# One remainder to 512 bytes for the operands of a layer's products, and bias rows stored once

## The chip, the cores and the metric

The kernel runs on one core of a Trainium2 chip. Times are device microseconds (us) of one execution. TensorE (PE) multiplies, VectorE (DVE), ScalarE (ACT) and GpSimd (POOL) do the rest, SyncE (SP) issues most transfers. PEld is PE's loading of weights, the operand that stays in the array during one product; the other operand, 512 columns at most, moves through it.

## What is computed

One layer of a decoder on x of 2,048 tokens by 1,024, all in float32:

```python
h = layer_norm(x, ln0_g, ln0_b)
qa, ka, va, qb, kb, vb, gate = split(h @ w_in)            # 1024 -> 4096 columns
ya = dilated_mixture(qa, ka, va, rel_bias)                # 8 heads of 64
yb = stick_breaking(qb, kb, vb)                           # 8 heads of 64
y = concat(ya, yb) * silu(gate)
out = layer_norm(ALPHA * h + y @ w_out + b_out, ln_g, ln_b)
```

The dilated mixture runs three windows (dilation 1, 4 and 16) of 128 steps back. In each, a block of 128 queries meets the previous block of 128 keys and its own, and to each logit a bias is added that depends on the head and on the distance alone: `bias[q, j] = rel_bias[bucket(distance), head]`, with `distance = (128 + q - j) * dilation`, and a very negative number outside the window.

## The kernel before

**Precision.** Most products are made of three: each operand is split into a high part and a rest (`_hi`, `_lo`), and hi x hi, hi x lo and lo x hi are added. A product of 128 x 128 weights with 128 x 512 moving values is one matmul with its weight load.

**Stages.** The *front* (`front_phase`, to 502.79 us) normalises x, transposes it on PE with the tile `ident`, splits it into `h_hi`, `h_lo` (four pieces of 512 tokens) and projects 20 tiles of 128 columns: `products` (L398) issues 24 matmuls a group, 20 x 4 groups, the weights being `w_hi`, `w_lo`, the moving operand a piece of h. The *stick stage* (`stick_phase`, to about 1154 us) runs in steps: scores `z_ps` (L1044, L1045: weights `qb_hi`, `qb_lo`, moving `kb_both`), transposition of the stick weights `W` (L1055, moving operand `ident`), values `o_ps` (L1069, L1071: weights `dv`, moving `WT_hi`, `WT_lo`), and between them, dealt out step by step by the planner `deal`, the remaining 12 tiles of the projection (`proj_a`, L1086: weights `wa_hi`, `wa_lo`, moving h). Its first 24 projection matmuls run by themselves, ahead of the first step. DVE scans (L1166) and takes the low parts (L1174). The *dilated stage* (`dilated_phase`, to about 1456 us) runs in steps with lags: scores `s_ps` (L1447, L1448), DVE's minima with the bias (L1556), ACT's exponential (L1509), transposition of `prob` (L1456), DVE's copy (L1566), values `oa_ps` (L1475: weights `PT`, moving `va`). Heads are taken in pairs; the even head's keys and queries lie in the former places of `h_hi0`, `h_lo0`, `h_hi1`, the odd head's in tiles of their own; the reordered queries for dilation 16 of all heads lie in the place of `h_hi1`. The *output stage* (`output_phase`) multiplies by `w_out` (L1911: weights y, moving `wo`), adds the residual and normalises, in 16 blocks of 128 tokens of 48 matmuls. Of the eight pieces of w_out the first two lie in the place of `h_hi0` (the profile calls them h_hi), six in `wo_hi`, `wo_lo`. The first three blocks run ahead, beside the last merge of the dilated stage.

**Bias.** PE makes the bias rows from `onehot` and `rel_bias`: 3 dilations x 8 heads x 384 values, value `u` for distance 255 - u. POOL (L366 to L378) stores them in `toe_row_d`, loads each pair of rows 128 times, one copy per partition (L372, 12 loads into the places of x), stores these copies in `toe_d` of 3 x 8 x 128 x 384 (L376, 12 stores), and waits between the steps. `load_wa` for the first of the later weights (L283) waits on SP until the copies are stored, since it reuses the places of x. In the dilated stage `load_bias` (L741 to L745, three transfers for each head, issued a head ahead) reads from `toe_d` the skewed band in which partition q starts 383 values behind partition q - 1, so that column j holds the bias of query q and key j. DVE adds it forwards (`in1=bias[...][:, c, (2 - nk) * P:2 * P]`, L1556).

**Places in SBUF.** Tiles are placed one behind the other as declared, in multiples of 32 bytes, and freed with their stage. `ident` starts at byte 16,512 of each partition. From the declared sizes follow the remainders of the start addresses to 512; slices of these tiles start at multiples of 512 bytes behind them, except for the strided ones of the dilated scores:

| tiles | address of the first | remainder |
|---|---|---|
| ident | 16,512 | 128 |
| h_hi, h_lo (all eight), and what later lies in the first three | 17,216 | 320 |
| front: w_hi, w_lo | 185,440 | 96 |
| stick: W, WT_hi, WT_lo, wa, qb, kb_both | 90,944 | 320 |
| stick: dv | 127,616 | 128 |
| dilated: va, keys and queries of odd heads, ordered copies for dilation 4, PT, prob | 127,616 | 128 |
| output: wo_hi, wo_lo, y_hi, y_lo, y3 | 121,472 | 128 |

Of the kernel before, what the change touches and what calls it, by code (L numbers as in the profile page):

```python
# [50 lines left out]
def bucket_onehot():  # L51
# [4 lines left out]
    for c, dil in enumerate(DILATIONS):  # L56
        for u in range(TOE):
            delta = 2 * P - 1 - u
            if 0 <= delta <= BAND:
                dist = delta * dil  # L60
                if dist < max_exact:
                    b = dist
                else:
                    n = np.float32(dist)
                    b = max_exact + int(np.float32(np.log(n / np.float32(max_exact))
                                                   / np.log(MAX_DISTANCE / max_exact)
                                                   * (N_BUCKETS - max_exact)))
                    b = min(b, N_BUCKETS - 1)
                oh[b, c, u] = 1.0
            else:  # L70
                oh[N_BUCKETS, c, u] = 1.0
# [48 lines left out]
def front_phase(nc, block, x, w_tiles, ln_g, ln_b, rel_bias, onehot, toe_d, qk_hi_d, qk_lo_d, gate_d, va_d, dv_d,  # L120
                vend_d, wa_d, h_d, toe_moves, ident, mv, rstd, h_hi, h_lo):
# [7 lines left out]
    toe_sent, toe_spread, toe_stored = toe_moves  # L129
# [35 lines left out]
    with ExitStack() as stack:  # L165
# [7 lines left out]
        rb = m.sb("rb", [N_BUCKETS + 1, HEADS])  # L173
        w_raw = m.sb("w_raw", [P, KD, P])
# [21 lines left out]
        toe_row_d = nc.dram_tensor("toe_row_d", [3, HEADS, TOE], F32)  # L196
# [71 lines left out]
        def _(sp):  # L268
# [12 lines left out]
            def load_wa(a):  # L281
                if a == 0:
                    sp.wait_ge(toe_stored, 16 * 12)  # L283
# [57 lines left out]
        def _(pool):  # L341
# [23 lines left out]
            for c in range(3):  # L365
                pool.dma_start(toe_row_d[c], x_sb[3 + c][0:HEADS, 0:TOE]).then_inc(toe_sent, 16)  # L366
            pool.wait_ge(toe_sent, 16 * 3)
            PAIRED = [(c, h) for c in range(3) for h in range(0, HEADS, 2)]
            for first_of in range(0, len(PAIRED), X_SLOTS):
                some = PAIRED[first_of:first_of + X_SLOTS]  # L370
                for i, (c, h) in enumerate(some):
                    pool.dma_start(x_sb[i][:, 0:2 * TOE], toe_row_d[c, h:h + 2, :].rearrange("h u -> (h u)")  # L372
                                   .partition_broadcast(P)).then_inc(toe_spread, 16)
                pool.wait_ge(toe_spread, 16 * (first_of + len(some)))
                for i, (c, h) in enumerate(some):
                    pool.dma_start(toe_d[c, h:h + 2, :, :].rearrange("h p u -> p h u"),  # L376
                                   x_sb[i][:, 0:2 * TOE].rearrange("p (h u) -> p h u", h=2)).then_inc(toe_stored, 16)
                pool.wait_ge(toe_stored, 16 * (first_of + len(some)))  # L378
# [305 lines left out]
class HeadTiles:  # L684
# [56 lines left out]
    def load_bias(self, sp, toe_d, head, par):  # L741
        for c in range(3):
            flat = toe_d[c, bass.ds(head, 1), :, :].rearrange("o a b -> o (a b)")
            band = flat[:, P - 1:P - 1 + P * (TOE - 1)].rearrange("o (i u) -> (o i) u", u=TOE - 1)
            sp.dma_start(self.bias[par][:, c, :], band[:, 0:2 * P]).then_inc(self.bias_loaded[par], 16)  # L745


def stick_phase(nc, block, front, heads, a_stored, y_stored, h_hi, h_lo, wa_d, h_d, qk_hi_d, qk_lo_d, gate_d, dv_d, vend_d,
# [70 lines left out]
    with ExitStack() as stack:  # L819
# [8 lines left out]
        m.sb("gap_values", [P, 464])  # L828
# [3 lines left out]
        m.sb("gap_weights", [P, 560])  # L832
# [380 lines left out]
def dilated_phase(nc, block, stick, heads, tail, w_out, qk_hi_d, qk_lo_d, gate_d, va_d, toe_d, ident, y_d):  # L1213
# [59 lines left out]
    with ExitStack() as stack:  # L1273
        m = Memory(nc, stack)
        m.sb("gap_values_a", [P, CH])
# [266 lines left out]
        def _(dve):  # L1542
            dve.sem_inc(gated, 2)

            def minima(it, b):
# [9 lines left out]
                for c, idx, r, n, nk, col in bunch:  # L1555
                    last = dve.tensor_tensor_reduce(  # L1556
                        out=neg_s[b % NEG_SLOTS][:, col:col + nk * P], in0=s_ps[b % 2][:, col:col + nk * P],
                        in1=bias[par][:, c, (2 - nk) * P:2 * P], scale=-SCALE, scalar=3e38,
# [182 lines left out]
def output_phase(nc, block, banks, tail, x, mv_all, rstd_all, y_d, w_out, ident, ln0_g, ln0_b, b_out, ln_g, ln_b, out):  # L1741
# [20 lines left out]
    with ExitStack() as stack:  # L1762
        m = Memory(nc, stack)
        wo_hi = m.sb("wo_hi", [P, ORDINARY, D], F32R)
# [355 lines left out]
def build(nc, x, ln0_g, ln0_b, w_tiles, w_out, b_out, ln_g, ln_b, rel_bias, onehot, mask, out):  # L2120
    toe_d = nc.dram_tensor("toe_d", [3, HEADS, P, TOE], F32)
# [13 lines left out]
    with ExitStack() as stack:  # L2135
        ident = stack.enter_context(nc.sbuf_tensor("ident", [P, P], F32))
        mv = stack.enter_context(nc.sbuf_tensor("mv", [P, TB, 2], F32))
        rstd = stack.enter_context(nc.sbuf_tensor("rstd", [P, TB], F32))

        toe_moves = Memory(nc, stack).sems("toe_moves", 3)  # L2140
        with ExitStack() as held:
            h_hi = [held.enter_context(nc.sbuf_tensor("h_hi0", [P, KD, CH], F32R))]
            h_lo = [held.enter_context(nc.sbuf_tensor("h_lo0", [P, KD, CH], F32R))]
            with nc.Block() as block:
                h_hi.append(held.enter_context(nc.sbuf_tensor("h_hi1", [P, KD, CH], F32R)))
                with ExitStack() as mixing:
                    h_lo.append(mixing.enter_context(nc.sbuf_tensor("h_lo1", [P, KD, CH], F32R)))
                    with ExitStack() as front:
# [3 lines left out]
                                                gate_d, va_d, dv_d, vend_d, wa_d, h_d, toe_moves, ident, mv, rstd, front_hi,  # L2152
# [41 lines left out]
```

## Time and profile before

| | us |
|---|---|
| median of 3 runs (lowest, highest) | 1658.01 (1655.92, 1660.64) |
| the profiled execution | 1657.32 |
| its span, first to last instruction | 1655.5 |
| PE busy | 1616.5 (98%) |
| PE loading weights | 1375.0 (83%) |
| DVE busy | 1132.4 (68%) |
| ACT busy | 721.4 (44%) |
| POOL busy | 414.0 (25%) |
| mean granted clock of PE | 0.996 of 2.4 GHz |

The time of an execution is its span and some 2 us around it. Matmuls are pipelined: a row of PE reads the time from start to modelled end of one, which overlaps the next; how fast they follow each other is read from their starts. Weight loads run beside the matmul in front of them.

### The profile page before, as it was taken

How to read it: one execution, taken by the hardware profiler on the slowest of the kernel's cores; microseconds unless marked ns; L12 is line 12 of the kernel's file. 1: busy time of each engine (PE TensorE's matmuls, PEld its weight loads, DVE VectorE, ACT ScalarE, POOL GpSimd, SP SyncE). 2: the span in 40 equal slices, each digit the busy share in tenths (PEclk: the TensorE clock that was granted, in tenths of full speed). 3: DMA queues.
4: the chain of work that ended last, by engine and by line, in shares of the span. 5: the costliest groups of instructions: out<-in, count | busy, mean ns of one | idle time of the engine just before them, and what ended most of it. 6: DMA issues, size and time to landing. Idle time of an engine off the chain costs nothing.

```text
span 1655.5 us, 26798 instructions
## 1 busy us (share of the span) xinstructions
PE 1616.5 (98%) x9102; PEld 1375.0 (83%) x9102; DVE 1132.4 (68%) x2188; ACT 721.4 (44%) x1788; POOL 414.0 (25%) x260
## 2 busy tenths in 40 slices
PE   5999999999999999999999999999999999999997
PEld 4777888888888888888888888887999999988886
DVE  5731124322226888888888898888678787878887
ACT  5541113201214555555555555555676767641000
POOL 2202100000000111111111111113478778771232
PEclk9999999999999999999999999999999999999999
DMA  5337856545659564946494648442657677555542
GB/s 188 143 119 261 308 219 222 205 141 171 207 184 297 174 204 132 294 140 197 137 290 140 194 135 251 142 151 80 182 147 212 163 213 198 150 187 195 164 154 77
DMA packets 185358, 305.01 MB, mean 184 GB/s; under 512 B 52185, under 2 KB 109076, under 8 KB 180436
## 3 DMA queue, kind: packets, MB, share of 16 engines
q1 hardware_dynamic: 180756, 294.01, 56.2%
q0 software_dynamic: 2400, 9.48, 1.7%
q8 instruction: 62, 1.02, 0.3%
q14 instruction: 60, 0.49, 0.1%
q10 hardware_dynamic: 2080, 0.01, 0.1%
HBM read 190.38 MB, written 108.73 MB: 181 GB/s over the span
## 4 chain that ended last, share of the span: by engine, by line
PE 83%; DVE 6%; issue 4%; DMA 2%; ACT 2%; SPq 1%; POOL 1%; DVEq 0%; POOLq 0%; ACTq 0%
PE proj L398 25%; PE proj_a L1086 14%; PE out_ps L1911 7%; PE wt_ps L1055 7%; PE oa_ps L1475 6%; PE o_ps L1071 4%; PE o_ps L1069 4%; PE z_ps L1045 3%; PE z_ps L1044 3%; PE pt_ps L1456 3%; PE s_ps L1447 3%; PE s_ps L1448 2%; DVE WT_lo L1174 1%; SPq L1365 1%; PE vtp L398 1%
## 5 line engine op out<-in xcount | busy, mean ns | idle before, releaser
L1119 ACT ACTIVATE WT_hi<-wt_ps 128x512 fp32r<-128x512 f32 (+1 forms) x320 | 171.1, 535 | 298.6 <-PE wt_ps L1055 298.4
L1166 DVE TENSOR_TENSOR_SCAN W<-w,W,zeros 128x512 f32<-128x512 f32 x192 | 257.3, 1340 | 44.2 <-ACT w L1111 42.4
L398 PE MATMUL proj<-h_hi,w_hi 128*128 128x512 f32 x608 | 246.9, 406 | 4.5 <-DVE h_lo L578 3.3
L398 PE MATMUL proj<-h_lo,w_hi 128*128 128x512 f32 x608 | 241.0, 396 | 0.0
L398 PE MATMUL proj<-h_hi,w_lo 128*128 128x512 f32 x608 | 240.8, 396 | 0.0
L1509 ACT ACTIVATE prob<-neg_s,rows 128x256 f32<-128x256 f32 (+1 forms) x384 | 173.5, 453 | 89.9 <-DVE rows L1556 89.2
L1174 DVE TENSOR_TENSOR WT_lo<-wt_ps,WT_hi 128x512 fp32r<-128x512 f32 (+1 forms) x320 | 187.1, 585 | 2.2 <-ACT WT_hi L1119 2.2
L1055 PE MATMUL wt_ps<-ident,W 128*128 128x128 f32 x1088 | 174.0, 275 | 6.5 <-DVE WT_lo L1174 5.4
L1023 POOL TENSOR_TENSOR y_sum<-y_sum,ends 64x512 f32<-64x512 f32 x32 | 34.4, 1074 | 563.6 <-DVE y_sum L1181 563.6
L1111 ACT ACTIVATE w<-z_ps 128x512 f32<-128x512 f32 (+2 forms) x320 | 169.2, 529 | 8.1 <-PE z_ps L1045 8.1
L1055 PEld LDWEIGHTS wt_ps<-ident,W 128*128 128x128 f32 x1088 | 130.6, 140 | 45.1 <-DVE WT_lo L1174 18.4
L1556 DVE CUSTOM_DVE_ANT_0 neg_s<-s_ps,h_lo 128x256 f32<-128x256 f32 (+1 forms) x384 | 122.9, 363 | 64.0 <-PE s_ps L1448 54.6
L1086 PE MATMUL proj_a<-h_lo,wa_hi 128*128 128x512 f32 x384 | 152.2, 396 | 0.0
L1475 PE MATMUL oa_ps<-va,PT 128*128 128x64 f32 x1200 | 151.9, 269 | 0.0
L1086 PE MATMUL proj_a<-h_hi,wa_hi 128*128 128x512 f32 x384 | 151.4, 394 | 0.0
L1086 PE MATMUL proj_a<-h_hi,wa_lo 128*128 128x512 f32 x384 | 150.9, 393 | 0.0
L1475 PEld LDWEIGHTS oa_ps<-va,PT 128*128 128x128 f32 x1200 | 147.0, 192 | 0.0
L1069 PE MATMUL o_ps<-WT_hi,dv 128*128 128x512 f32 (+1 forms) x320 | 142.4, 445 | 0.0
L398 PEld LDWEIGHTS proj<-h_hi,w_hi 128*128 128x128 f32 x608 | 114.7, 189 | 32.5 <-DVE h_lo L578 5.2
L1166 DVE TENSOR_TENSOR_SCAN W<-w,ones_above 128x128 f32<-128x128 f32 (+3 forms) x128 | 114.0, 891 | 37.9 <-ACT w L1111 35.9
L398 PEld LDWEIGHTS proj<-h_hi,w_lo 128*128 128x128 f32 x608 | 114.7, 189 | 27.6
L398 PEld LDWEIGHTS proj<-h_lo,w_hi 128*128 128x128 f32 x608 | 114.9, 189 | 24.7
(198 smaller groups left out, 3168.2 us busy)
## 6 DMA issues: line engine op xcount, KB each, us to landing
wa_hi<-wa_d SPq DMA_DIRECT2D x48, 512.0 KB, 4.0
wa_lo<-wa_d SPq DMA_DIRECT2D x48, 512.0 KB, 5.0
wa_d<-x_sb SPq DMA_DIRECT2D x24, 512.0 KB, 3.7
va_d<-st SPq DMA_DIRECT2D x48, 256.0 KB, 2.6
va<-va_d SPq DMA_DIRECT2D x12, 1024.0 KB, 8.4
w_raw<-in_w_tiles SPq DMA_DIRECT2D x18, 512.0 KB, 5.0
x_sb<-in_x SPq DMA_DIRECT2D x16, 512.0 KB, 5.7
qk_hi_d<-st SPq DMA_DIRECT2D x32, 256.0 KB, 2.4
```

The lines of the kernel that those rows point to most:

```text
L398: last = pe.matmul(acc_of(n)[:], w[w_slot(t)][:, k, :], h[ch][:, k, :], start=(k, a) == (0, 0), stop=(k, a) == (KD - 1, 2))
L1055: last = pe.transpose(t_ps[n % T_SLOTS][:, i * P:(i + 1) * P], W[(QB * u + i) % W_SLOTS][:, j * P:(j + 1) * P], ident[:])
L1069: pe.matmul(o[:, cols], dv[h % 2][:, c * QB + j, :], WT_hi[n % PART_SLOTS][:, cols], start=c == g and j == 0, stop=False)
L1086: last = pe.matmul(acc[a % 2][:], wt[a % 2][:, k, :], ht[ch % 2][:, k, :], start=rest == 0, stop=rest == KD * 3 - 1)
L1111: act.activation(w[n % W_IN][:, 0:width], z_ps[n % Z_SLOTS][:, 0:width], ACT.Sigmoid, scale=-SCALE).then_inc(w_done, 1)
L1119: act.activation(WT_hi[n % PART_SLOTS][:, cols], t_ps[n % T_SLOTS][:, cols], ACT.Copy) \
L1166: dve.tensor_tensor_scan(W[n % W_SLOTS][:, 0:width][:, ::-1], w[n % W_IN][:, 0:width][:, ::-1], above[:, ::-1], first, ALU.mult, ALU.max). ...
L1174: dve.tensor_tensor(WT_lo[n % PART_SLOTS][:, cols], t_ps[n % T_SLOTS][:, cols], WT_hi[n % PART_SLOTS][:, cols].bitcast(F32), ALU.subtract) ...
L1475: last = pe.matmul(out, PT[b % PART_SLOTS][:, w], v[c][:, idx - nk + 1 + kb, par * DH:(par + 1) * DH], start=(kb == 0), stop=(kb == nk - 1))
L1509: last = act.activation(prob[b % SCORE_SLOTS][:, col:col + nk * P], neg_s[b % NEG_SLOTS][:, col:col + nk * P], ACT.Exp, scale=-1.0, bias=r ...
L1556: last = dve.tensor_tensor_reduce(out=neg_s[b % NEG_SLOTS][:, col:col + nk * P], in0=s_ps[b % 2][:, col:col + nk * P], in1=bias[par][:, c, ...
L1911: last = pe.matmul(acc[(n % FIRST) * HALVES + half][:], y_of(y, n, k), wo(w, i)[:, cols], start=(i, a) == (0, 0), stop=(i, a) == (KD - 1, 2))
```

## The change

First part: six fillers are put in or resized (`gap_before_h` 16 values of 4 bytes, `gap_before_w` 56, `gap_values` 464 to 512, `gap_weights` 560 to 512, `gap_values_a` 512 to 560, `gap_before_wo` 48). No other tile changes. All remainders in the table above become 384, but for ident, which stays at 128.

Second part: the rows are made in reverse order (value u for distance u - 128), stored once in `toe_d` of 3 x 8 x 384 and not copied; `toe_row_d`, the 12 loads and 12 stores and two semaphores go. `load_bias` reads for partition p the 256 values from p + 1 on, so the 128 pieces of a head overlap. They give column j the bias of key 255 - j, and DVE reads them backwards. SP's wait in front of the first later weights is now for the three small stores.

```diff
@@ bucket_onehot
-                oh[b, c, u] = 1.0
+                oh[b, c, TOE - 1 - u] = 1.0
             else:
-                oh[N_BUCKETS, c, u] = 1.0
+                oh[N_BUCKETS, c, TOE - 1 - u] = 1.0
@@ front_phase
         rb = m.sb("rb", [N_BUCKETS + 1, HEADS])
+        m.sb("gap_before_w", [P, 56])
         w_raw = m.sb("w_raw", [P, KD, P])
...
-        toe_row_d = nc.dram_tensor("toe_row_d", [3, HEADS, TOE], F32)
...
                 if a == 0:
-                    sp.wait_ge(toe_stored, 16 * 12)
+                    sp.wait_ge(toe_sent, 16 * 3)
...
             for c in range(3):
-                pool.dma_start(toe_row_d[c], x_sb[3 + c][0:HEADS, 0:TOE]).then_inc(toe_sent, 16)
-            pool.wait_ge(toe_sent, 16 * 3)
-            PAIRED = [(c, h) for c in range(3) for h in range(0, HEADS, 2)]
-            for first_of in range(0, len(PAIRED), X_SLOTS):
-                some = PAIRED[first_of:first_of + X_SLOTS]
-                for i, (c, h) in enumerate(some):
-                    pool.dma_start(x_sb[i][:, 0:2 * TOE], toe_row_d[c, h:h + 2, :].rearrange("h u -> (h u)")
-                                   .partition_broadcast(P)).then_inc(toe_spread, 16)
-                pool.wait_ge(toe_spread, 16 * (first_of + len(some)))
-                for i, (c, h) in enumerate(some):
-                    pool.dma_start(toe_d[c, h:h + 2, :, :].rearrange("h p u -> p h u"),
-                                   x_sb[i][:, 0:2 * TOE].rearrange("p (h u) -> p h u", h=2)).then_inc(toe_stored, 16)
-                pool.wait_ge(toe_stored, 16 * (first_of + len(some)))
+                pool.dma_start(toe_d[c], x_sb[3 + c][0:HEADS, 0:TOE]).then_inc(toe_sent, 16)
@@ HeadTiles.load_bias
         for c in range(3):
-            flat = toe_d[c, bass.ds(head, 1), :, :].rearrange("o a b -> o (a b)")
-            band = flat[:, P - 1:P - 1 + P * (TOE - 1)].rearrange("o (i u) -> (o i) u", u=TOE - 1)
-            sp.dma_start(self.bias[par][:, c, :], band[:, 0:2 * P]).then_inc(self.bias_loaded[par], 16)
+            row = toe_d[c, bass.ds(head, 1), 1:TOE]
+            sp.dma_start(self.bias[par][:, c, :], bass.AP(row.tensor, row.offset, [[1, P], [1, 2 * P]])) \
+                .then_inc(self.bias_loaded[par], 16)
@@ stick_phase
-        m.sb("gap_values", [P, 464])
+        m.sb("gap_values", [P, 512])
         dv = m.ring("dv", 2, [P, TB, 2 * DH], F32R)
         zeros = m.sb("zeros", [P, CH])
-        m.sb("gap_weights", [P, 560])
+        m.sb("gap_weights", [P, 512])
@@ dilated_phase
-        m.sb("gap_values_a", [P, CH])
+        m.sb("gap_values_a", [P, CH + 48])
...
-                        in1=bias[par][:, c, (2 - nk) * P:2 * P], scale=-SCALE, scalar=3e38,
+                        in1=bias[par][:, c, 0:nk * P][:, ::-1], scale=-SCALE, scalar=3e38,
@@ output_phase
         m = Memory(nc, stack)
+        m.sb("gap_before_wo", [P, 48])
         wo_hi = m.sb("wo_hi", [P, ORDINARY, D], F32R)
@@ build
-    toe_d = nc.dram_tensor("toe_d", [3, HEADS, P, TOE], F32)
+    toe_d = nc.dram_tensor("toe_d", [3, HEADS, TOE], F32)
...
         rstd = stack.enter_context(nc.sbuf_tensor("rstd", [P, TB], F32))
-        toe_moves = Memory(nc, stack).sems("toe_moves", 3)
+        stack.enter_context(nc.sbuf_tensor("gap_before_h", [P, 16], F32))
+        toe_sent = Memory(nc, stack).sem("toe_sent")
```

## Rows read from the trace of the kernel before

**Rows 1.** Busy time by stage; columns: stretch, length, engines, clock, DMA share, GB/s

```profile
130.00:502.79 372.79, 372.79 (x1666) 301.21 (x1665) 94.26 (x142) 72.20 (x126) 18.29 (x30) 1.00 0.62 217
502.79:1154.00 651.21, 644.73 (x3481) 535.94 (x3480) 568.21 (x714) 346.13 (x714) 92.39 (x64) 1.00 0.59 185
1154.00:1456.00 302.00, 298.75 (x2552) 293.33 (x2551) 232.11 (x1007) 209.36 (x809) 217.72 (x75) 0.99 0.66 176
1456.00:1655.50 199.50, 190.07 (x893) 157.36 (x892) 169.18 (x214) 31.33 (x52) 66.70 (x44) 0.99 0.47 158
```

**Rows 2.** Chain of waits by line: 0 to 130, 130 to 502, 502 to 1154 us

```profile
by line: PE proj L398 45.0%; PE vtp L398 10.8%; PE ln_tp L391 8.3%; DVE stats L559 6.6%; DMA x_sb<-in_x 5.5%; DVE h_lo L578 4.9%; DVE x_sb L567 3.1%; ACT ln_tp L474 2.3%; ACT h_hi L477 1.9%; DVE st L598 1.8%; ACT x_sb L515 1.8%; ACT w_hi L4
...
by line: PE proj L398 96.1%; PE vtp L420 3.8%; PE ln_tp L451 0.2%
...
by line: PE proj_a L1086 35.4%; PE wt_ps L1055 16.8%; PE o_ps L1071 8.9%; PE o_ps L1069 8.7%; PE z_ps L1045 8.5%; PE z_ps L1044 8.2%; issue 5.7%; DVE WT_lo L1174 3.1%; DVE W L1166 2.1%; ACT w L1111 1.2%; DVE st_a L1189 0.4%; DVE y_sum L1181
```

**Rows 3.** Timeline of PE at 502.79 us; columns: start us, us, engine, line, operation

```profile
497.19 0.40 PE L398 MATMUL proj<-h_hi,w_hi 128*128 128x512 f32 x1
...
502.79 0.39 PE L1086 MATMUL proj_a<-h_hi,wa_hi 128*128 128x512 f32 x1
...
508.24 0.22 PE L1044 MATMUL z_ps<-kb_both,qb_hi 128*128 128x128 f32 x1
```

**Rows 4.** Timeline of PE in the output stage

```profile
1570.01 0.63 PE L1911 MATMUL out_ps<-h_hi,y_hi 128*128 128x512 f32 x2
...
1572.81 0.39 PE L1911 MATMUL out_ps<-wo_hi,y_hi 128*128 128x512 f32 x1
...
1580.99 0.63 PE L1911 MATMUL out_ps<-h_hi,y_hi 128*128 128x512 f32 x2
```

**Rows 5.** Stick stage: groups by shape (count, busy us, mean ns), then timeline of PE

```profile
L1069 PE MATMUL o_ps<-WT_hi,dv 128*128 128x512 f32 x224 | 107.4, 479 | 0.0
...
L1071 PE MATMUL o_ps<-WT_lo,dv 128*128 128x512 f32 x224 | 89.0, 397 | 0.0
L1045 PE MATMUL z_ps<-kb_both,qb_lo 128*128 128x512 f32 x224 | 88.2, 394 | 0.0
L1044 PE MATMUL z_ps<-kb_both,qb_hi 128*128 128x512 f32 x224 | 87.5, 391 | 0.0
...
850.25 0.49 PE L1055 MATMUL wt_ps<-ident,W 128*128 128x128 f32 x3
850.49 0.36 PE L1069 MATMUL o_ps<-WT_hi,dv 128*128 128x256 f32 x1
```

**Rows 6.** Groups: weight loads of the transpositions (count, busy us, mean ns)

```profile
L1055 PEld LDWEIGHTS wt_ps<-ident,W 128*128 128x128 f32 x1088 | 130.6, 140 | 45.1 <-DVE WT_lo L1174 18.4 <-issue 1.6 <-DVE W L1166 0.4
...
L1456 PEld LDWEIGHTS pt_ps<-ident,prob 128*128 128x128 f32 x600 | 69.8, 143 | 2.5 <-ACT prob L1509 2.3
```

**Rows 7.** DMA issues by tile or line: issue ns min/median/max, first and last start; landing us

```profile
L372 POOL DMA_DIRECT2D x_sb<-toe_row_d x12: 536/538/587, 135.7 to 167.6; - x12
...
L376 POOL DMA_DIRECT2D toe_d<-x_sb x12: 712/715/744, 150.9 to 176.8; - x12
...
L286 SPq DMA_DIRECT2D x_sb<-in_w_tiles x12: 432/506/766, 223.5 to 460.0; - x12
...
L745 SPq DMA_DIRECT2D h_lo<-toe_d x24: 332/434/787, 1001.1 to 1398.7; - x24
...
DMA to landing us min/median/max: 8.0/12.3/14.7
```

**Rows 8.** Groups of DVE by shape: the minima and the scan (mean ns)

```profile
L1556 DVE CUSTOM_DVE_ANT_0 neg_s<-s_ps,h_lo 128x256 f32<-128x256 f32 x216 | 84.6, 421 | 28.6 <-PE s_ps L1448 28.3 <-issue 0.2
...
L1556 DVE CUSTOM_DVE_ANT_0 neg_s<-s_ps,h_lo 128x128 f32<-128x128 f32 x168 | 41.2, 288 | 35.4 <-PE s_ps L1448 26.3 <-issue 8.2 <-ACT prob L1509 0.9
...
L1166 DVE TENSOR_TENSOR_SCAN W<-w,ones_above 128x256 f32<-128x256 f32 x32 | 29.1, 908 | 10.4 <-ACT w L1111 9.2
...
L1166 DVE TENSOR_TENSOR_SCAN W<-w,ones_above 128x128 f32<-128x128 f32 x32 | 13.3, 417 | 4.4 <-ACT w L1111 4.4
```

More of the change, by code:

```diff
@@ L120, in front_phase @@
 def front_phase(nc, block, x, w_tiles, ln_g, ln_b, rel_bias, onehot, toe_d, qk_hi_d, qk_lo_d, gate_d, va_d, dv_d,
-                vend_d, wa_d, h_d, toe_moves, ident, mv, rstd, h_hi, h_lo):
-    toe_sent, toe_spread, toe_stored = toe_moves
+                vend_d, wa_d, h_d, toe_sent, ident, mv, rstd, h_hi, h_lo):
     LEAD = 3
@@ L2151, in build @@
                         front_end = front_phase(nc, block, x, w_tiles, ln0_g, ln0_b, rel_bias, onehot, toe_d, qk_hi_d, qk_lo_d,
-                                                gate_d, va_d, dv_d, vend_d, wa_d, h_d, toe_moves, ident, mv, rstd, front_hi,
+                                                gate_d, va_d, dv_d, vend_d, wa_d, h_d, toe_sent, ident, mv, rstd, front_hi,
                                                 front_lo)
```

## The prediction

> **What bounds the kernel now.** I read the busy times by stage first, then the chain of waits, then the spacing of single products. By stage [rows 1]: TensorE (PE) is busy in all of the 372.8 us from 130 to 502.79 us (first projection), in 645 of 651 us of the stick-breaking stage, in 299 of 302 us of the dilated stage, in 190 of 199.5 us of the rest. Its granted clock there is 0.99 to 1.00, the 2.4 GHz level, so the clock has nothing to give. VectorE (DVE) comes next, with 568 of 651 us and 232 of 302 us. The chain of waits says the same [rows 2]: from 130 to 502 us it is 96.1% projection products; before 130 us they hold 45.0 + 10.8%. What counts is thus how far apart two products start, not who waits for whom.
>
> Here the trace holds an experiment on the change's first part. The last 24 products of the first projection start at 497.19 and end where the next kind starts, at 502.79: 5.60 us, 233.3 ns each. The next 24 products have the same shape (512 columns) and the same order, and run to 508.24: 5.45 us, 227 ns each [rows 3]. The first 24 take weights with remainder 96 and moving operands with remainder 320, the next 24 have 320 for both. The output stage repeats it: 12 products with moving operands at 320 and weights (y) at 128 take 2.80 us (233.3 ns), the 36 behind them, both at 128, take 8.18 us (227.2 ns) [rows 4]. So equal remainders are worth 6.2 ns of 233.3, whether the common value is 320 or 128; I expect the same of 384.
>
> **Part 1, the fillers.** *First projection:* 20 tiles x 4 pieces x 24 = 1,920 products go from 96/320 to 384/384. On the chain they hold 96.1% of 372 us = 357.5 us, and 55.8% of 130 us = 72.5 us [rows 2]: 430 us / 233.3 ns = 1,843 products. At 6.2 to 6.6 ns (the ends of rounding; I take 6.4) this is **11.8 us**. What is late next in this stage is nothing near: DVE is busy 94 of 373 us [rows 1].
>
> *Stick stage, values products* (dv weights at 128, WT at 320, then both at 384): both matmuls of a pair are compared with the pair of score products, which has the same width and equal remainders. A score pair reads 391 + 394 ns. The second values product reads 397; the first reads 479, but its start is modelled early: it stands 0.24 us behind the start of three transpositions (850.25 to 850.49) that take 0.109 us each, so about 85 ns too soon, and is some 395 to 398 [rows 5]. That is 8 to 10 ns a pair, and as much again may sit in the weight load that follows. 224 pairs of full width give 2.0 us, the 96 narrower ones some 0.4: **2.4 us**. The projections (wa and h at 320) and scores of this stage already agree and stay at 0: from below, since a shift of all by 64 bytes moves no difference, and at most, if the values products are what throws them out of step, 1,152 + 640 products x 4 ns = 7 us. I take 0, since nothing is shown; the end stays for the range. DVE's share of 87% and PE's idle time of 6.5 us there [rows 1] say that up to 1 us of it can turn into waits for DVE.
>
> *Output stage:* in blocks 3 to 15 a quarter of the products, 13 x 12 = 156, have weights at 128 and wo at 320: 156 x 6.2 ns = **1.0 us**. The first three blocks mix remainders too, but run beside the last merge, which sets the end there: 0.
>
> *Dilated stage:* values, transposed weights and most scores already agree (128/128 for odd heads, 320/320 for even ones); its products are short and the weight loads fill it, 293 of 302 us [rows 1]. **0.1 us** for the scores at dilation 16 of odd heads. *Transpositions* have ident (128, not moved) against W, before 320, now 384, and prob, before 128, now 384. With differences of 192 and of 0 their weight loads read 140 and 143 ns [rows 6]: no price for either difference, so 0 for 256; if the new difference cost the 3 ns between those loads, 2,000 x 3 ns = 6 us, the end for the range.
>
> **Part 2, the bias rows.** Removed: 12 broadcast loads and 12 stores of 384 KB and three waits in the front, on POOL's queue, which has nothing behind them until the next stage. The loads start at 135.7 us, the last store at 176.8 [rows 7], and PE is never idle then [rows 1]: 0. The wait on SP in front of the first load of later weights ends earlier; that load starts at 223.5 us [rows 7], its turn in SP's order, long after the last store: 0. Moved: 24 bias loads keep their count, their 128 rows of 1 KB and their place on SP's queue; only the source addresses now overlap in 1.5 KB. Before, they land in 8.0 to 14.7 us [rows 7] and are issued a head (302 / 8 = 38 us) ahead. Behind them on the queue stand the values load and the move of rows to memory that the merge waits for. The nearest row for many reads of one source is the removed broadcast itself: 8 x 384 KB from rows of 3 KB, issued from 135.7 and all landed by 150.9, when the stores that wait for them start: 207 GB/s beside other traffic [rows 7]. At that rate 384 KB take 1.9 us: no more than 1 us late per head, covered by over 20 us. So 0; ends -1 (less traffic) and +2 us.
>
> DVE now reads the bias backwards in its 384 minima. No row has that operation with a backward input. I take 0, from the forward rows: 421 and 288 ns for 256 and 128 columns are about 1 ns a column [rows 8], and an address that counts down needs no more elements. The other end is the scan, which reads and writes backwards: 908 and 417 ns for the same widths [rows 8]. This would add 216 x 487 + 168 x 129 ns = 127 us to DVE.
>
> **Sum.** 11.8 + 2.4 + 1.0 + 0.1 = 15.3 us. The profiled execution took 1657.3 us (span 1655.5): 1642.0. The median of the runs shown is 1658.0, 0.7 above it: **1642.7 us**.
>
> **Rivals.** (a) *Everything falls into step:* without the odd values products the stick stage's projections and scores go to 227 ns as well, up to 7 us more, some 5 on the chain: 1637.5. For it: the first 24 products of the stage hold 227 ns while later ones don't [rows 3, 5]. Against: the disorder starts as soon as widths are mixed, before any values product. Chance 0.17. (b) *Only half the gain:* at 384, with ident left at 128, the stream settles at 230 ns, not 227, or the short loads lose what the long ones win: 1650. Chance 0.17. (c) *The fillers do nothing:* the cause at 502.79 us is not the address but, say, the PSUM banks or the tile's place in memory; both parts give 0: 1658. The same cut in the output stage, on one and the same set of banks, speaks against it [rows 4]. Chance 0.07. The Trainium skill would take this side: "SBUF — State Buffer", in "Who interferes with whom", gives PE two independent read ports, one for the moving operand and one for the weight load, and says that PE never waits on anyone. By it the sum would be 0 and the time 1658; the spacings in this trace disagree with it, 233.3 against 227 ns. (d) *Backward reads are slow:* at the scan's price DVE has 232 + 127 = 359 us of work in a stage of 302, and the minima stand between PE's scores and everything behind them: +57 us, 1700. It decides as soon as DVE's extra work passes its slack of 70 us, 0.9 ns a column. Against: the scan's price can be its recurrence. Chance 0.05.
>
> **Numbers.** Forecast 0.54, (a) 0.17, (b) 0.17, (c) 0.07, (d) 0.05. The range leaves out (c), (d) and the ends of (a) and (b): 1635 to 1651. A change under 0.3% (5 us) can't be told from none. Faster by more is the forecast, (a) and (b): 0.88; within 0.3%, (c): 0.07; slower, (d): 0.05.
>
> **What would show it.** Right: products of the first projection 227 ns apart; the stage of 372.8 us about 10 us shorter; the 397 ns of the second values product near 393; the quarter of the output products at 227; no POOL transfers near 150 us; minima still 421 and 288 ns. Wrong: 233 ns in the first projection (c), near 230 (b), minima near 900 ns and idle stretches of PE in the dilated stage (d), or scores waiting on bias loads that land after 30 us.

## The result, and the profile after

The changed kernel takes **1645.2 us** (median of 5 runs, 1643.9 to 1650.87), the kernel before, timed beside it, 1656.71 us (5 runs, 1655.92 to 1660.64). The ratio is 0.9935, with an interval of 0.9913 to 0.9958: faster, by 11.5 us where 15.3 were forecast. The forecast of 1642.7 is 2.5 us below the median and inside the range; 1.3 us of the 3.8 that the gain fell short are hidden in it by luck, since this median of the kernel before is 1.3 us less than the 1658.0 from which the forecast subtracts. The profiled execution took 1645.2 us with a span of 1643.4, 1.3 us above the lowest run.

The page after, its busy times and DMA queues:

```profile
PE 1604.2 (98%) x9102; PEld 1374.2 (84%) x9102; DVE 1131.3 (69%) x2188; ACT 721.8 (44%) x1788; POOL 398.8 (24%) x236
...
q0 software_dynamic: 96, 0.04, 0.0%
```

PE still bounds the kernel. POOL's queue, the software one, carries 0.04 MB, where it was 9.48 MB: the broadcasts and copies of the bias rows are gone.

Busy time by stage after, cut at the first instruction of each next kind (stretch, length, busy time of PE, its weight loads, DVE, ACT and POOL, clock, DMA share, GB/s):

```profile
130.00:492.61 362.61, 362.61 (x1663) 300.38 (x1662) 94.13 (x142) 71.69 (x125) 3.25 (x6) 1.00 0.59 196
492.61:1151.91 659.30, 651.99 (x3521) 540.33 (x3520) 573.09 (x721) 350.59 (x721) 97.85 (x65) 1.00 0.60 183
1151.91:1456.91 305.00, 302.57 (x2617) 300.35 (x2617) 235.09 (x1025) 211.65 (x824) 220.71 (x78) 0.99 0.68 183
1456.91:1643.40 186.49, 176.68 (x786) 145.55 (x785) 160.55 (x187) 24.80 (x28) 58.03 (x40) 0.98 0.46 154
```

The same cuts in the kernel before; in [rows 1] the last two were put 8 and 12 us earlier:

```profile
502.79:1162.42 659.63, 652.61 (x3521) 540.96 (x3520) 573.10 (x721) 350.38 (x721) 97.97 (x65) 1.00 0.59 183
1162.42:1467.89 305.47, 302.77 (x2617) 300.20 (x2617) 235.19 (x1025) 211.65 (x824) 220.60 (x78) 0.99 0.68 182
1467.89:1655.50 187.61, 178.18 (x786) 145.47 (x785) 161.21 (x187) 24.79 (x28) 58.24 (x40) 0.99 0.46 154
```

The stage behind 130 us went from 372.79 us [rows 1] to 362.61. The stick-breaking stage, where 2.4 us were forecast, gave 0.3. With each stage taken from its first product to the first product of the next, the two spans differ like this (us, worked out from the starts in the two timelines):

| | before | after | gain | forecast |
|---|---|---|---|---|
| first product starts | 15.4 | 14.8 | 0.6 | 0 |
| first projection | 487.4 | 477.8 | 9.6 | 11.8 |
| stick-breaking stage | 659.6 | 659.3 | 0.3 | 2.4 |
| dilated stage | 305.5 | 305.0 | 0.5 | 0.1 |
| output stage, to the last product | 178.8 | 177.5 | 1.3 | 1.0 |
| behind the last product | 8.8 | 9.0 | -0.2 | 0 |
| span | 1655.5 | 1643.4 | 12.1 | 15.3 |

The 0.6 us ahead of the first product is PE's first wait, for ACT's x_sb; the change touches nothing ahead of it. Over the kernels that ran, a projection with unchanged spacing read 487.4 to 488.6 us and the stick stage 659.1 to 660.7 (660.9 in boundary_more, which has added products there), so a stage of one execution is known to about 1 us.

The first projection's last 24 products, the first 24 of the next stage, and a block of the output stage (PE's timeline after; start us, length us, engine, line, operation), which answer to [rows 3] and [rows 4]:

```profile
487.17 0.39 PE L385 MATMUL proj<-h_hi,w_hi 128*128 128x512 f32 x1
...
492.61 0.39 PE L1073 MATMUL proj_a<-h_hi,wa_hi 128*128 128x512 f32 x1
...
498.05 0.22 PE L1031 MATMUL z_ps<-kb_both,qb_hi 128*128 128x128 f32 x1
...
1558.43 0.61 PE L1899 MATMUL out_ps<-h_hi,y_hi 128*128 128x512 f32 x2
...
1561.15 0.39 PE L1899 MATMUL out_ps<-wo_hi,y_hi 128*128 128x512 f32 x1
...
1569.31 0.61 PE L1899 MATMUL out_ps<-h_hi,y_hi 128*128 128x512 f32 x2
```

From 487.17 to 492.61 are 5.44 us for 24 products, 226.7 ns each, where they took 233.3; the next 24 take 5.44 us, 0.01 less than before. In the output stage the 12 products of the first quarter take 2.72 us and the 36 behind them 8.16: 226.7 ns in both parts. In the places from which the prediction read its price the gain is 6.6 ns a product, the upper end of its 6.2 to 6.6. The whole of the first projection gave less; the part on the prediction says where.

The groups that answer to [rows 5], [rows 6] and [rows 8] (count, busy us, mean ns), and the issue and landing of the bias loads [rows 7]:

```profile
L1056 PE MATMUL o_ps<-WT_hi,dv 128*128 128x512 f32 x224 | 106.5, 475 | 0.0
L1032 PE MATMUL z_ps<-kb_both,qb_lo 128*128 128x512 f32 x224 | 88.1, 393 | 0.0
L1058 PE MATMUL o_ps<-WT_lo,dv 128*128 128x512 f32 x224 | 88.0, 393 | 0.0
L1031 PE MATMUL z_ps<-kb_both,qb_hi 128*128 128x512 f32 x224 | 87.9, 393 | 0.0
...
L1042 PEld LDWEIGHTS wt_ps<-ident,W 128*128 128x128 f32 x1088 | 130.4, 140 | 46.0 <-DVE WT_lo L1161 19.4 <-issue 1.7 <-DVE W L1153 0.4
L1443 PEld LDWEIGHTS pt_ps<-ident,prob 128*128 128x128 f32 x600 | 70.0, 143 | 1.9 <-ACT prob L1496 1.6
...
L1543 DVE CUSTOM_DVE_ANT_0 neg_s<-s_ps,h_lo 128x256 f32<-128x256 f32 x216 | 84.6, 421 | 28.8 <-PE s_ps L1435 28.5 <-issue 0.2
L1543 DVE CUSTOM_DVE_ANT_0 neg_s<-s_ps,h_lo 128x128 f32<-128x128 f32 x168 | 41.2, 288 | 35.6 <-PE s_ps L1435 26.4 <-issue 8.2 <-ACT prob L1496 0.9
...
L731 SPq DMA_DIRECT2D h_lo<-toe_d x24: 332/432/847, 991.2 to 1388.2; - x24
...
DMA to landing us min/median/max: 8.8/12.1/14.1
```

The values products went from 479 and 397 ns to 475 and 393, as forecast; but the first of the two score products rose from 391 to 393. Transpositions (140 and 143), minima (421 and 288) and bias loads (12.1 us to landing, before 12.3) are where they were.

### The profile page after: what moved, and what is told of

It is laid out like the page before. It is cut to its first block, busy times and chain, and to the rows that moved or that the text cites. A ratio compares the mean times of both kernels' runs of the same rounds, so it can differ in the third digit from the quotient of the medians.

```text
span 1643.4 us, 26773 instructions
## 1 busy us (share of the span) xinstructions
PE 1604.2 (98%) x9102; PEld 1374.2 (84%) x9102; DVE 1131.3 (69%) x2188; ACT 721.8 (44%) x1788; POOL 398.8 (24%) x236
## 4 chain that ended last, share of the span: by engine, by line
PE 86%; DVE 6%; issue 3%; ACT 1%; DMA 1%; POOL 1%; SPq 1%; DVEq 0%; ACTq 0%; POOLq 0%
PE proj L385 25%; PE proj_a L1073 14%; PE out_ps L1899 7%; PE oa_ps L1462 7%; PE wt_ps L1042 7%; PE pt_ps L1443 4%; PE o_ps L1058 4%; PE o_ps L1056 4%; PE z_ps L1032 3%; PE z_ps L1031 3%; PE s_ps L1434 3%; PE s_ps L1435 3%; DVE WT_lo L1161 1%; DMA b_col<-in_ln_b 1%; PE vtp L407 1%
## 5 line engine op out<-in xcount | busy, mean ns | idle before, releaser
L385 PE MATMUL proj<-h_lo,w_hi 128*128 128x512 f32 x608 | 237.3, 390 | 0.0
```

What stands on the lines that cost most here:

```text
L385: last = pe.matmul(acc_of(n)[:], w[w_slot(t)][:, k, :], h[ch][:, k, :], start=(k, a) == (0, 0), stop=(k, a) == (KD - 1, 2))
```

## The experiments

The theory before them: a stream of 512-column products runs at 227 ns where weights and moving operand have one remainder to 512 bytes, at 233 where not; the bias part costs nothing; and in the stick stage the pairs that came into step gave back elsewhere what they won. All figures by stage are from one profiled execution each. "Difference" is the weights' address less the moving operand's, to 512 bytes.

### The two parts alone

```
fillers_alone: before.py with the six fillers of the change
bias_alone:    after.py with the six fillers taken back
```

> The kernel before with the six fillers and the old bias path. If the gain is the fillers' alone: some 11.5 us under the kernel before (about 1645 us), with products of the first projection 228 ns apart instead of 234. If the bias part brought some of it (less traffic around 150 us): 1648 or more.

> The changed kernel with its fillers taken back, so the bias rows stored once, overlapping loads, backward reads. My theory (part 2 is worth 0): 1656.7 us within 1.5, minima at 421 and 288 ns, bias loads landing in 8 to 15 us. Rival (the copies cost the front something): 1654 or less.

Measured: fillers_alone 1644.54 us (4 runs), ratio to the kernel before 0.9902 (0.9869 to 0.9935). Its first projection is 477.9 us, the stick stage 659.5, the output stage 177.65: those of the changed kernel within 0.2 us. bias_alone has a ratio of 1.0011 (0.9988 to 1.0035); its stages are 488.6, 659.5 and 179.0 us, within 1.2 us of before. So the fillers carry the gain. But the expected 1656.7 within 1.5 was missed: the median was 1662.79 (10 runs, against 1658.18 for the kernel before), and the dilated stage of the profiled execution reads 310.7 us. The section on the clock shows where these microseconds lie. They are not in the operations that the bias part changes, since its minima and its bias loads stand still; whether the bias part makes such executions more frequent is another question, and stays open there. The rows of bias_alone:

```profile
L1542 DVE CUSTOM_DVE_ANT_0 neg_s<-s_ps,h_lo 128x256 f32<-128x256 f32 x216 | 84.6, 421 | 30.6 <-PE s_ps L1434 30.2 <-issue 0.2
L1542 DVE CUSTOM_DVE_ANT_0 neg_s<-s_ps,h_lo 128x128 f32<-128x128 f32 x168 | 41.2, 288 | 37.5 <-PE s_ps L1434 28.3 <-issue 8.2 <-ACT prob L1495 1.0
...
DMA to landing us min/median/max: 2.4/12.2/14.1
```

(The landing is that of all transfers of toe_d, the three stores among them.)

### Parts of the fillers

```
 front_filler, in before.py:
+        m.sb("gap_before_w", [P, 56])
 values_filler, in before.py:
-        m.sb("gap_values", [P, 464])
+        m.sb("gap_values", [P, 512])
-        m.sb("gap_weights", [P, 560])
+        m.sb("gap_weights", [P, 512])
 all_128, in after.py:
-        stack.enter_context(nc.sbuf_tensor("gap_before_h", [P, 16], F32))
+        stack.enter_context(nc.sbuf_tensor("gap_before_h", [P, 80], F32))
```

front_filler puts only the first projection's weights to 320, where h lies already; values_filler only puts dv to 320, beside WT; all_128 shifts everything behind ident by 256 bytes more, so that the operands share ident's 128 too.

> The kernel before with the filler ahead of the front's weights alone: weights and moving operands of the first projection both at remainder 320, nothing else moved. Theory (equal remainders are what counts, at whatever value): the front shortens by 10 us as with the whole change, 1647 us in all, products 227 to 228 ns apart. Rival (384, or the shift of h, matters by itself): less than 7 us.

> The kernel before with the fillers around dv alone: dv moves from 128 to 320, the remainder of WT, of the scores and of the projection in the stick stage. Theory: both matmuls of a values pair drop by 4 ns (the second one reads 393 ns instead of 397), scores and projections keep 391 and 394 ns, so the stage (659.6 us) shortens by 1.8 to 2.4 us. Rival (the step stays as long, since the ns saved come back in the scores and projections behind them, as in the changed kernel): values pairs shorter, stage within 0.7 us of before.

> The changed kernel with the filler ahead of h at 80 values instead of 16: every operand, ident too, has remainder 128. Theory A (what the stick stage lost again, 2 ns a score pair and 1 ns a projection, comes from ident, now 256 bytes off instead of 192): those go back to 391 and 394 ns or lower and the stage shortens by 1 to 3 us against the changed kernel, the whole to about 1643 us. Theory B (the mixture of widths keeps the stream out of step whatever the addresses are): the stage stays within 0.7 us of the changed kernel's 659.3 us and the time at 1645 us.

Measured, in us by stage (worked out from timelines), and the spacing of products in ns:

| | projection | spacing | stick | dilated | output | timed |
|---|---|---|---|---|---|---|
| before | 487.4 | 233.2 | 659.6 | 305.5 | 178.8 | |
| after | 477.8 | 227.4 | 659.3 | 305.0 | 177.5 | 0.9935 (0.9913 to 0.9958) |
| front_filler | 478.9 | 227.7 | 660.7 | 304.8 | 178.9 | 0.9929 (0.9901 to 0.9957) |
| values_filler | 488.3 | 233.3 | 660.5 | 305.0 | 178.9 | 1.0001 (0.9983 to 1.0019) |
| all_128 | 477.5 | 227.4 | 659.6 | 305.8 | 177.4 | 0.9935 (0.9919 to 0.9952) |

One filler of 224 bytes makes the gain in the projection, at 320 as at 384 and 128: the value doesn't matter, the agreement does. The values filler alone is worth nothing: its stick stage is even 0.9 us longer than before, within what one execution can tell but outside the 0.7 us of the rival. Its groups show why:

```profile
L1069 PE MATMUL o_ps<-WT_hi,dv 128*128 128x512 f32 x224 | 106.5, 476 | 0.0
L1045 PE MATMUL z_ps<-kb_both,qb_lo 128*128 128x512 f32 x224 | 88.3, 394 | 0.0
L1071 PE MATMUL o_ps<-WT_lo,dv 128*128 128x512 f32 x224 | 88.0, 393 | 0.0
L1044 PE MATMUL z_ps<-kb_both,qb_hi 128*128 128x512 f32 x224 | 87.9, 392 | 0.0
```

Both values products are down (479 and 397 before), but the first score product rises from 391 to 392. The intervals between starts say more. Summed over the stick stage, in us, all widths, mean and extremes over the kernels (worked out from all starts in the timelines; on the left before, bias_alone and front_filler, on the right after, fillers_alone, values_filler, all_128 and the three sweeps of the next part, whose stick stage is that of after):

| from, to | dv at another remainder (3 kernels) | dv at WT's (7 kernels) |
|---|---|---|
| values to values | 91.4 (91.36 to 91.43) | 90.5 (90.46 to 90.52) |
| values to projection | 63.0 (62.93 to 62.99) | 62.2 (62.12 to 62.19) |
| scores to scores | 62.35 (62.31 to 62.38) | 62.9 (62.79 to 62.94) |
| scores to transposition | 73.7 (73.45 to 73.84) | 74.2 (73.94 to 74.86) |
| projection to projection | 194.4 (193.92 to 195.23) | 194.6 (194.25 to 194.88) |
| the stage | 660.0 (659.5 to 660.7) | 659.7 (659.1 to 660.5) |

Behind values products 0.9 + 0.8 = 1.7 us are won, behind score products 0.5 + 0.5 = some 1.0 lost, in ranges that don't overlap, though both score operands keep their difference of 0. (Of the kernels below, wa_off, with its projection weights moved too, keeps the first of the two losses with 62.75 and not the second, with 73.57 us from scores to transposition; so the second 0.5 is the less certain.) The projections' 0.2 is within their spread. ident has no part in it: values_filler, where it lies 192 bytes off W, all_128, where it agrees, and the changed kernel, 256 off, have the same 62.80 to 62.91 us from scores to scores.

### Which differences cost

Three kernels give each of the three slots of the first projection's weights another difference, the moving operands staying at 384:

```
 sweep_b, in after.py (sweep_a: gaps 8, 8, 16 and 96; sweep_c: 96, 16, 8 and 8):
-        w_hi = m.ring("w_hi", W_SLOTS, [P, KD, P], F32R)
-        w_lo = m.ring("w_lo", W_SLOTS, [P, KD, P], F32R)
+        w_hi, w_lo = [], []
+        for slot, gap in enumerate((48, 16, 16)):
+            m.sb(f"gap_slot{slot}", [P, gap])
+            w_hi.append(m.sb(f"w_hi{slot}", [P, KD, P], F32R))
+            w_lo.append(m.sb(f"w_lo{slot}", [P, KD, P], F32R))
+        m.sb("gap_slot3", [P, 48])
```

> The changed kernel with the front's three weight slots 32, 64 and 128 bytes (mod 512) above the remainder of h. From group 12 on each tile of 96 products uses one slot, so one trace gives the spacing at three differences. Theory (only equality counts): 233 ns in all three. Rival (the cost depends on how far apart they are): small differences cost less, 227 to 230 ns at 32 bytes.

> The same with differences of 192, 256 and 320 bytes. Theory (only equality counts): 233 ns in all three, as at 288 in the kernel before. Rival (the period is 256, not 512): 227 ns at 256, since ident would then agree with the rest too.

> The same with differences of 384, 448 and 480 bytes, that is 128, 64 and 32 below. Theory (only equality counts): 233 ns in all three. Rival (sign matters, since one operand is read twice as fast as the other): other values than at 128, 64 and 32 above.

One slot's run of 72 products lies between two starts of PE's timeline. In sweep_b the slot with 192, then that with 256:

```profile
174.57 0.40 PE L389 MATMUL proj<-h_hi,w_hi 128*128 128x512 f32 x1
...
191.06 0.39 PE L389 MATMUL proj<-h_hi,w_hi 128*128 128x512 f32 x1
...
196.55 0.40 PE L389 MATMUL proj<-h_hi,w_hi 128*128 128x512 f32 x1
...
212.89 0.39 PE L389 MATMUL proj<-h_hi,w_hi 128*128 128x512 f32 x1
```

16.49 us are 229.0 ns each, 16.34 us are 226.9. In sweep_a the slots with 128 and with 32:

```profile
152.98 0.39 PE L389 MATMUL proj<-h_hi,w_hi 128*128 128x512 f32 x1
...
169.71 0.40 PE L389 MATMUL proj<-h_hi,w_hi 128*128 128x512 f32 x1
...
175.29 0.40 PE L389 MATMUL proj<-h_hi,w_hi 128*128 128x512 f32 x1
...
192.09 0.40 PE L389 MATMUL proj<-h_hi,w_hi 128*128 128x512 f32 x1
```

16.73 us and 16.80: 232.4 and 233.3 ns. All ten differences, the first one's from the changed kernel:

| difference | 0 | 32 | 64 | 128 | 192 | 256 | 320 | 384 | 448 | 480 |
|---|---|---|---|---|---|---|---|---|---|---|
| ns a product | 226.7 | 233.3 | 233.3 | 232.4 | 229.0 | 226.9 | 233.3 | 232.4 | 228.9 | 233.3 |

Pairs that lie 256 apart agree within 0.2 ns: 0 and 256, 64 and 320, 128 and 384, 192 and 448; so does the kernel before, with 288, and 32. In this stream what counts is the remainder to **256** bytes, not 512, and my "only equality to 512 counts" falls. Between, the price is not symmetric: 192 costs 2 ns, 64 all of 6.6. That the three slots differ only by their address is shown by the changed kernel, where all three run at 226.7 ns. The stages follow, each from the one execution that a sweep has: with mean spacings of 233.0, 229.8 and 231.5 ns the three projections take 487.9, 482.7 and 485.7 us; 477.8 us and the 1,843 products of the prediction times the difference to the changed kernel's mean of 227.4 would give 488.1, 482.2 and 485.4.

### The projections of the stick stage, put off

```
 wa_off, in after.py:
+        m.sb("gap_before_wa", [P, 72])
         for slot in range(2):
             wa_hi.append(m.sb(f"wa_hi{slot}", [P, KD, P], F32R))
             wa_lo.append(m.sb(f"wa_lo{slot}", [P, KD, P], F32R))
+        m.sb("gap_behind_wa", [P, 56])
```

> The changed kernel with the projection weights of the stick stage at remainder 160, so 224 below the moving operands, as the front's weights were in the kernel before. Theory (in the stick stage widths are mixed, the stream is out of step anyway, 231 ns a projection, and an unequal remainder costs little more): projections at 231 to 233 ns, the stage at most 2 us longer, the first 24 projections of the stage at 233 ns. Rival (an unequal remainder costs its 6 ns on top, wherever it is): projections at 237 ns, 1,152 of them, the stage 6 to 7 us longer.

The timeline of wa_off, at the same three places as above:

```profile
487.56 0.39 PE L385 MATMUL proj<-h_hi,w_hi 128*128 128x512 f32 x1
...
493.01 0.39 PE L1075 MATMUL proj_a<-h_hi,wa_hi 128*128 128x512 f32 x1
...
498.60 0.22 PE L1033 MATMUL z_ps<-kb_both,qb_hi 128*128 128x128 f32 x1
```

Now the first 24 products of the stage are the slow ones: 5.59 us against 5.45 just before, 233 against 227 ns. The step at the stage's start has changed sides with the address. But behind them, among transpositions and narrow products, two projections in succession start 232.7 ns apart against 231.5 in the changed kernel (means of the intervals under 250 ns, without the first 24 products), more than in any of the others (231.1 to 231.6). The whole stage, 660.1 us against 659.3, stays within the spread of the table above, and the time, 1646.69 us (8 runs), ratio 0.9937 (0.9916 to 0.9959), is that of the changed kernel: the rival falls. In this mixed stream a difference of 288 costs 1.2 ns a product, not 6, and a difference of 0 does not bring 227.

### The clock at the start of the dilated stage

The dilated stage took 303.8 us in fillers_alone and 310.7 in bias_alone. The cause stands in the granted clock (stretch, length, busy PE, weight loads, DVE, ACT, POOL, clock, DMA share, GB/s), here of fillers_alone and of bias_alone:

```profile
1150.00:1155.00 5.00, 4.19 (x26) 3.05 (x24) 2.67 (x14) 2.60 (x4) 1.42 (x2) 1.00 0.00 0
1155.00:1160.00 5.00, 4.45 (x32) 3.94 (x32) 3.79 (x27) 5.00 (x27) 2.35 (x2) 1.00 0.30 54
```

```profile
1160.00:1165.00 5.00, 4.47 (x28) 3.43 (x28) 2.52 (x8) 2.57 (x4) 1.17 (x2) 1.00 0.00 0
1165.00:1170.00 5.00, 4.16 (x28) 3.82 (x27) 3.41 (x28) 4.49 (x23) 2.16 (x3) 0.80 0.13 30
1170.00:1190.00 20.00, 20.00 (x96) 20.00 (x96) 8.85 (x37) 9.26 (x36) 4.22 (x2) 0.54 1.00 275
```

1.00 is the 2.4 GHz level and 0.50 the 1.2 GHz one. In bias_alone PE falls to the lower one just behind the boundary and stays there for (0.20 x 5 + 0.46 x 20) / 0.5 = 20.4 us; in fillers_alone it doesn't fall at all, and PE was busy 4.2 to 4.5 of 5 us in both. The changed kernel and the one before have 6.8 us of it, sweep_b 3.4, sweep_c 34. Sweep_c, behind its boundary:

```profile
1160.00:1165.00 5.00, 4.17 (x30) 3.83 (x30) 3.47 (x26) 4.13 (x18) 2.31 (x2) 0.83 0.13 29
1165.00:1190.00 25.00, 25.00 (x117) 25.00 (x117) 10.88 (x45) 11.55 (x47) 8.31 (x3) 0.50 0.91 269
```

The dilated stage grows with it: 303.8 us with none (fillers_alone) or 3.4, 304.8 to 305.8 with 6.8 (six kernels), 310.2 and 310.7 with 20.5, 314.7 with 34. PE's pauses are not what sets the length: from 16 us ahead of the first dilated product to 6 behind it they are the same to 0.03 us in fillers_alone, the changed kernel, bias_alone and sweep_c, the longest of 0.77 to 0.79 us. To try whether the level falls without them, two kernels fill them with products of 512 columns into a bank in which nothing is held, 8 in boundary and 15 in boundary_more; nobody reads them:

```
 boundary, in after.py:
-            for semaphore, count in stick.banks:
+            def keep_busy(times):
+                for _ in range(times):
+                    pe.matmul(y_ps[0][:], q_hi2[0][:, 0:P], k_both[0][:, 0:CH], start=True, stop=True)
+
+            pe.wait_ge(*stick.banks[2])
+            pe.wait_ge(heads.first_loaded, 16 * HeadTiles.FIRST_LOADS)
+            keep_busy(3)
+            for semaphore, count in stick.banks[:2]:
                 pe.wait_ge(semaphore, count)
...
+                if isinstance(it, int) and it == 0:
+                    keep_busy(({0: 1, 1: 2, 2: 1, 3: 1}).get(s, 0))
```

> The changed kernel with eight more matmuls of 512 columns, whose results nobody reads, where PE waits at the start of the dilated stage. Looked at here: in the profiled executions so far PE's clock stands at its 1.2 GHz level there for 0 to 34 us, and the dilated stage takes 303.8 us with 0 us of it, 305 with 6.8, 310.5 with 20.5, 314.7 with 34.1. Theory (the pauses and short matmuls at the boundary bring the clock down, and filling them keeps it up): no half-clock stretch at the boundary, dilated stage near 304 us plus at most 1 us for the added matmuls, runs within 2 us of each other, median 1644 us or lower. Rival (it comes down whatever stands in the pauses): stretches of 3 to 34 us remain and the median is 1645 to 1647 us.

> The same with 15 added matmuls instead of eight. Theory: as with eight, the clock stays up, and the time is 1 to 1.5 us above it since the added matmuls no longer fit in the pauses. Rival (eight were too few to matter): only here does the stretch vanish.

Stretches of boundary:

```profile
1150.00:1155.00 5.00, 4.98 (x30) 3.85 (x29) 2.50 (x11) 2.50 (x4) 1.35 (x2) 1.00 0.01 3
1155.00:1160.00 5.00, 4.87 (x34) 4.32 (x33) 4.00 (x26) 5.00 (x27) 2.58 (x2) 1.00 0.30 52
```

PE is busy 4.98 and 4.87 of 5 us, the clock stays, and the dilated stage takes 303.5 us; boundary_more's takes 304.1, with nothing more to win. Over all executions that were timed together with these two, the mean clock was 0.998 or above in 6 of 6 and 4 of 4 with the filling, in 2 of 8 of wa_off and in 6 of 15 of the kernel before. Timed earlier and on another chip, though, fillers_alone has it in 4 of 4 without any filling, so ten executions are a sign and no proof. Timed: boundary 1645.13 us (1644.42 to 1645.85), ratio 0.9912 (0.9895 to 0.9929); boundary_more 1646.17, ratio 0.9914 (0.9892 to 0.9937). The changed kernel's own interval, 0.9913 to 0.9958, overlaps both. So the filling went with the absence of long executions (wa_off had 1656.14 and 1657.03 at a mean clock of 0.988, the changed kernel 1650.87 at 0.990), but it does not lower the best time: 1644.42 against 1643.9, and the expected median of 1644 or lower was missed. A version that surely beats the changed kernel was not found.

One rival was left untested: that the new bias path makes the lower level more frequent or longer. In bias_alone 6 of 10 executions have a mean clock of 0.992 or less, in the kernel before, timed beside it, 1 of 20 (three have 0.993 or less). Of the other kernels with the new path and without filling it is 2 of 5 (the changed kernel), 2 of 8 (wa_off), 0 of 4 (all_128) and 1 of the 3 sweeps; of those with the old one 0 of 4 (fillers_alone), 0 of 5 (front_filler) and 1 of 10 (values_filler). Times and chips differ between them, and the pauses of PE don't, so this decides nothing; but the bias part is shown to cost nothing only at a like clock (bias_alone's four executions at 0.996 or more take 1654.72 to 1658.4 us).

## Why the prediction was right, and where it was off

**The bound.** Right: the spacing of starts, not the waits, was what the fillers could move. PE's only wait of size in the stick stage, on WT_lo, is 5.4 us before and after.

**First projection, 11.8 us forecast, 9.6 measured.** The mechanism held, shown from three sides: front_filler alone brings the gain, the sweep brings it back to 233.3 at will, and wa_off moves the slow 24 products across the boundary. The mis-sized term was the number of products that gain the full price. The trace tells it by stretches, cut at the first product of groups 13, 35 and 67 of the 80, before and after:

```profile
105.91 0.50 PE L398 MATMUL proj<-h_hi,w_hi 128*128 128x512 f32 x1 [1.08 <-DVE w_lo L572]
...
231.80 0.48 PE L398 MATMUL proj<-h_hi,w_hi 128*128 128x512 f32 x1
...
424.39 0.40 PE L398 MATMUL proj<-h_hi,w_hi 128*128 128x512 f32 x1
```

```profile
105.36 0.50 PE L385 MATMUL proj<-h_hi,w_hi 128*128 128x512 f32 x1 [1.10 <-DVE w_lo L559]
...
227.80 0.47 PE L385 MATMUL proj<-h_hi,w_hi 128*128 128x512 f32 x1
...
416.45 0.39 PE L385 MATMUL proj<-h_hi,w_hi 128*128 128x512 f32 x1
```

| | products | before, us | after, us | gain a product, ns |
|---|---|---|---|---|
| from the first product of the stage to group 13 | 288 | 90.5 | 90.6 | none |
| groups 13 to 34 and 67 to 80, nearly all without other products | 864 | 204.3 | 198.6 | 6.6 |
| groups 35 to 66, four transpositions ahead of each | 768 | 192.6 | 188.7 | 5.1 |

The forecast had counted 1,843 products at 6.4 ns: some 211 of the first 288, where nothing came, and the 768 at 1.3 ns too much. These are 1.4 and 1.0 us; 0.2 came back in the uniform groups. In the first 12 groups, among the transpositions of x, the spacing inside a group went only from 233 to 231 ns, the value of the mixed stick stage, and what that won went mostly into waits, where PE runs with DVE (PE's waits there: who for whom, us, times, longest):

```profile
PE proj L385 <- DVE h_lo L565: 3.7, 5, 1.7
```

It was 3.3 us before. From group 13 on the kernels agree closely: the two lower rows of the table together read 396.9 us in the kernel before, bias_alone and values_filler and 387.3 in the changed kernel, fillers_alone and all_128, so that part of the gain, 9.6 us, is known to 0.1; the spread of 1 us between executions lies ahead of it (90.2 to 91.8 us up to group 13). front_filler alone has 387.7: its 32 groups with transpositions take 189.1 us, 0.4 more, and which of the addresses that it leaves alone brings them is not tested.

**Stick stage, 2.4 us forecast, 0.3 measured.** This step failed. The values pairs did become 8 ns shorter each (479 + 397 to 475 + 393), 1.7 us by the intervals of the table where 2.4 were counted. I had set the rest of the stage to 0 from below with the reason that a common shift moves no difference. But the score products, whose difference stayed 0, gave back some 1.0 us, in values_filler too, where no address but dv's and that of the tile of zeros behind it was moved against the kernel before. What is left, a few tenths, is what a comparison of stages here can't resolve. In this stream of mixed widths what a product costs depends on its neighbours and not only on its own operands. Why it settles near 231 ns stays open; that equal remainders of the values operands don't bring it to 227, nor ident 256, 192 or 0 bytes away, is shown.

**Output, 1.0 forecast, 1.3 measured; dilated, 0.1 and 0.5.** Right in kind. The output's first quarter went from 2.80 to 2.72 us a block, 1.0 us in 13 blocks; the rest is the 36 products behind it, 8.18 to 8.16 us a block, whose own difference was 0 before too. The dilated 0.5 us is less than executions with the same 6.8 us at the lower clock differ by (304.8 to 305.8), and is not claimed.

**The bias part, 0.** Right at a like clock; the rival of the section on the clock is open. bias_alone's interval holds 1, its projection, stick and output stages are those of before within 1.2 us, and the backward minima read 421 and 288 ns, to the nanosecond the forward ones. So reading backwards has no price in this operation; what the scan's 908 and 417 ns [rows 8] come from no run shows.

**The rivals.** (a) fell: the stick stage did not go to 227 ns. (b), 230 ns in the projection, fell, though some 231 is what the mixed stage holds; its other half, that some products lose what others win, is what the stick stage did. (c), no effect, fell with fillers_alone's ratio of 0.9902. The Trainium skill, "SBUF — State Buffer", "Who interferes with whom", speaks of engines that wait on each other, and no run here tests that; but by its two independent read ports of PE all ten differences would read the same, and they read 226.7 to 233.3 ns. Whether the ports are what they meet in is not shown. (d) fell with 421 and 288 ns.

## What to carry to other kernels

Where products of 512 columns follow each other, each with its own weights, put weights and moving operand at addresses with one remainder to 256 bytes; here it is worth 5.1 to 6.6 ns of 233 a product, and a filler of 224 bytes buys it. Look at the starts of single products, not at busy time or mean duration: a stage that is 100% busy still had 2.7% in it. Expect little of it where wide and narrow products alternate (the first 91 us of the projection and the stick stage gave next to nothing), and where runs of one kernel differ by 5 us and more, read the granted clock stage by stage before the change is blamed.

## What the runs showed that I had not expected

- The period of 256 bytes, and its asymmetry: 192 costs 2 ns and 64 the full 6.6. What in the chip makes it is not shown.
- At one place PE spends 0, 3.4, 6.8, 20.5 or 34 us at its 1.2 GHz level in the profiled executions, behind a boundary where PE is busy 4.2 to 4.5 of 5 us and never pauses for more than 0.8 us, which costs up to 11 us (303.8 to 314.7). The mean clocks of the runs go with their times (the kernel before: 1654.15 us at 0.998, 1668.34 at 0.988), so it is probably most of their spread; where in an execution the lower level lay is known for the profiled ones alone. Filling PE's pauses there went with a mean clock of 0.998 or more in 10 of 10 executions, as 4 of 4 had without it in fillers_alone. What decides between the lengths is open.
